# Second attention's weight loads held behind the gathered results, the last norm's gain rows on ScalarE's queue, first results scaled on arrival, and the first tile modulated ahead of the second tile's results

## What was changed

Four things. (1) SyncE issues the second attention's loads only as far as the chunks of its first two column blocks, then waits until both gathered results of tiles 0 and 1 have landed, and goes on. (2) The last norm's two rows are issued by ScalarE's queue behind expert 15's store, once VectorE has finished the norm that reads GB, ahead of the loop for further experts; SyncE no longer issues them. (3) The two gathered results of a tile have a semaphore each; ScalarE's scale waits for the first alone, and VectorE's sum for the second. (4) VectorE modulates tile 0 for the second attention before it sums tile 1's results, not after.

```diff
-        def load_chunks(e, q, m):
+        def load_chunks(e, q, m, end=None):
             while sent[0] < len(chunks):
                 n = sent[0]
+                if n == end:
+                    return
...
         def sp_attn_b(e, q):
+            for m in of["qb p0"]:
+                load_chunks(e, q, m, parts[of["qb p2"][0]][0])
+            for t in range(2):
+                q.wait_ge(*yf_in[t].at(f"m0 y {t}"))
+                q.wait_ge(*yg_in[t].at(f"m0 y {t}"))
             for blk in range(6):
...
@@ dve_norms
-                q.wait_ge(*gain_in[1].at(f"g {gain}"))
+                q.wait_ge(*(end_in.at("gains") if gain == "m1" else gain_in[1].at(f"g {gain}")))
...
@@ act_moe
+            if l == 1:
+                q.wait_ge(*dve.at("o1 x 1"))
+                for row, slot in ((A["ln_ffn_g_2"], 1), (A["ln_ffn_b_2"], 0)):
+                    e.dma_start(GB[:, slot, :], spread_rows(row[1:2, :])).then_inc(*end_in.up("gains" if slot == 0 else None, by=16))
             act_further(e, q, l)
...
         def act_add_up(e, q, l, t):
             s, ya = f"m{l}", x_pair[t % 2][0]
-            q.wait_ge(*yg_in[t % 2].at(f"{s} y {t}"))
+            q.wait_ge(*yf_in[t % 2].at(f"{s} y {t}"))
...
         def dve_add_results(e, q, l, t):
             s, (ya, yb) = f"m{l}", x_pair[t % 2]
             q.wait_ge(*act.at(f"{s} first {t}"))
+            q.wait_ge(*yg_in[t % 2].at(f"{s} y {t}"))
...
@@ pool_take
-                                         *yg_in[t % 2].up(f"{s} y {t}" if k else None, by=16))
+                                         *(yg_in if k else yf_in)[t % 2].up(f"{s} y {t}", by=16))
...
@@ dve_moe
                 dve_add_up(e, q, 0, 0)
+                dve_modulate_b(e, q, 0)
                 dve_add_results(e, q, 0, 1)
-                dve_modulate_b(e, q, 0)
                 dve_add_gated(e, q, 0, 1, 0)
                 dve_hidden_lo(e, q, "qb", 0)
...
@@ sp_moe
             sp_further(e, q, l)
-            if l == 1:
-                q.wait_ge(*dve.at("o1 x 1"))
-                sp_ffn_gains(e, q, 1, "m1")
```

More of the change, by code:

```diff
@@ L162, in build @@
         raw_in = [count(f"weight_landed{i}") for i in range(NRAW)]
-        first_in, const_in, ctx_in, fill_in, out_in = (count(n) for n in (
-            "first_landed", "consts_landed", "ctx_landed", "fill_landed", "out_landed"))
+        first_in, const_in, ctx_in, fill_in, end_in, out_in = (count(n) for n in (
+            "first_landed", "consts_landed", "ctx_landed", "fill_landed", "last_gains_landed", "out_landed"))
         bias_in, hid_in, fold_in, g1_in, g2_in = ([count(f"{n}{i}") for i in range(2)] for n in (
             "mod_bias_landed", "hidden_rows_landed", "fold_rows_landed", "attention_gate_landed", "expert_gate_landed"))
-        x_in, mod_out, gain_in, hd_out, yd_out, yd_end, xg_in, yg_in = ([count(f"{n}{i}") for i in range(2)] for n in (
-            "x_landed", "mod_stored", "gain_landed", "hd_stored", "yd_stored", "yd_last_stored", "xg_landed", "yg_landed"))
+        x_in, mod_out, gain_in, hd_out, yd_out, yd_end, xg_in, yf_in, yg_in = ([count(f"{n}{i}") for i in range(2)] for n in (
+            "x_landed", "mod_stored", "gain_landed", "hd_stored", "yd_stored", "yd_last_stored", "xg_landed",
+            "first_results_landed", "second_results_landed"))
         more_pe, more_act, more_dve, more_gate, more_up, more_down, more_xg, more_yd = (count(f"more_{n}") for n in (
@@ L1453, in dve_norms @@
                 q.wait_ge(*pool.at(f"{s} rstd {g}"))
-                q.wait_ge(*gain_in[1].at(f"g {gain}"))
+                q.wait_ge(*(end_in.at("gains") if gain == "m1" else gain_in[1].at(f"g {gain}")))
                 e.scalar_tensor_tensor(x, x, mv(g, 0), GB[:, 1, :], ALU.subtract, ALU.mult).then_inc(*dve.up())
-                q.wait_ge(*gain_in[0].at(f"b {gain}"))
+                if gain != "m1":
+                    q.wait_ge(*gain_in[0].at(f"b {gain}"))
                 q.wait_ge(*dve.last())
@@ L2430, in dve_weights @@
                 for g in range(2):
+                    q.wait_ge(*yf_in[g].at(f"m0 y {2 + g}"))
                     q.wait_ge(*yg_in[g].at(f"m0 y {2 + g}"))
```

## The program it belongs to

```python
# per layer of the second model, after the attention's residual and norm (x: tokens x 1024)
h = x * (1 + scale) + shift                    # modulation, rows from the condition
gates = two chosen experts' weights per token  # 16 experts
y = sum over e of gates[:, e] * ((silu(h @ w_gate[e]) * (h @ w_up[e])) @ w_down[e])
x = layer_norm(ALPHA * x + gate_row * y) * ln_ffn_g[l] + ln_ffn_b[l]
# next: attention of layer 1 on x * (1 + scale) + shift: h @ wqkv_b (6 blocks of 512 columns), softmax, ...
# after layer 1: x of the 256 tokens is the output
```

## Where the time went without the edit

| what | before |
|---|---|
| time, median of 3 | 2602.8 us |
| profiled execution: its own time / its span | 2598.35 us / 2596.3 us |
| mean granted TensorE clock | 0.951 |
| TensorE, VectorE, ScalarE busy share | 90%, 63%, 51% |
| TensorE busy from 1925 to 1935 us / from 1935 to 1945 us | 0.00 us / 1.94 us |
| DMA share, GB/s from 1925 to 1935 us | 0.95, 371 |
| second tile's sum of results (VectorE, line 2305, at 1938.29) | 1.27 us |
| low halves of the first tile's transposes (VectorE, line 446, two, at 1944.61) | 1.43 us |
| TensorE busy from 2560 to 2575 us | 0.00 us |
| two gain rows' loads issued by SyncE (line 1301) | 2560.07 and 2560.46 us |

### Profiler output for the unedited kernel

The page is one execution under the profiler, slowest core; times in us unless marked ns, Lnnn a source line. Parts: engine busy times, 40 slices in busy tenths (PEclk is TensorE's granted clock), DMA queues, the critical chain, the costliest instruction groups (busy, mean ns, idle before and its releaser), DMA issues. The chain is left out here.

```text
span 2596.3 us, 28832 instructions
## 1 busy us (share of the span) xinstructions
PE 2340.0 (90%) x11288; PEld 1871.6 (72%) x11288; DVE 1630.9 (63%) x2347; ACT 1330.4 (51%) x2013; POOL 152.4 (6%) x146
## 2 busy tenths in 40 slices
PE   8998889999999988999899987999958975999993
PEld 6887657888888767788776665777846854888851
DVE  5556345655555635555644577998977377899942
ACT  5555444555555535455423432877843252788830
POOL 0001000000000100000000000111112000011001
PEclk9999899999999989999999997999979987999987
DMA  7765375576676443676622357999973304899983
GB/s 259 259 220 185 125 283 172 188 250 233 212 245 226 163 175 132 203 257 231 209 81 82 131 182 274 355 363 369 373 276 97 99 1 146 315 374 361 360 295 114
DMA packets 177695, 575.81 MB, mean 222 GB/s; under 512 B 20102, under 2 KB 28742, under 8 KB 145809
## 3 DMA queue, kind: packets, MB, share of 16 engines
q1 hardware_dynamic: 153120, 504.02, 55.1%
q10 hardware_dynamic: 13776, 51.58, 5.0%
q0 software_dynamic: 10656, 18.29, 2.0%
HBM read 538.69 MB, written 55.67 MB: 229 GB/s over the span
## 5 line engine op out<-in xcount | busy, mean ns | idle before, releaser
L322 DVE TENSOR_TENSOR LO<-RAW,HI 128x1024 fp32r<-128x1024 f32 x558 | 660.0, 1222 | 203.2 <-ACT HI L308 201.6
L308 ACT ACTIVATE HI<-RAW 128x1024 fp32r<-128x1024 f32 x558 | 570.6, 1055 | 362.2 <-PE PS L380 197.5
L378 PE MATMUL PS<-HI,FR 128*128 128x512 f32 (+2 forms) x1808 | 698.9, 387 | 24.9 <-DVE FR L446 6.5
L380 PE MATMUL PS<-HI,FR 128*128 128x512 f32 (+2 forms) x1808 | 691.5, 382 | 0.0
L379 PE MATMUL PS<-LO,FR 128*128 128x512 f32 (+2 forms) x1808 | 690.8, 382 | 0.0
L308 ACT ACTIVATE HI<-RAW,SM 128x512 fp32r<-128x512 f32 (+2 forms) x576 | 361.0, 681 | 280.8 <-PE PS L380 159.3
L324 DVE SCALAR_TENSOR_TENSOR LO<-RAW,SM,HI 128x512 fp32r<-128x512 f32 (+2 forms) x576 | 379.2, 709 | 199.8 <-ACT HI L308 199.8
L378 PEld LDWEIGHTS PS<-HI,FR 128*128 128x128 f32 x1808 | 344.9, 191 | 95.6 <-issue 11.0
L380 PEld LDWEIGHTS PS<-HI,FR 128*128 128x128 f32 x1808 | 344.5, 191 | 66.4
L379 PEld LDWEIGHTS PS<-LO,FR 128*128 128x128 f32 x1808 | 345.0, 191 | 63.0
L446 DVE TENSOR_TENSOR FR<-PS,FR 128x512 fp32r<-128x512 f32 x224 | 144.0, 675 | 144.1 <-ACT FR L442 143.6
(11 more groups left out here) (311 smaller groups left out, 2304.0 us busy)
## 6 DMA issues: line engine op xcount, KB each, us to landing
RAW<-in_w_ffn_in SPq DMA_DIRECT2D x88, 1024.0 KB, 5.2
RAW<-in_w_gate SPq DMA_DIRECT2D x68, 1024.0 KB, 7.5
RAW<-in_w_up SPq DMA_DIRECT2D x68, 1024.0 KB, 6.9
RAW<-in_w_down SPq DMA_DIRECT2D x64, 1024.0 KB, 7.0
RAW<-in_w_ada SPq DMA_DIRECT2D x48, 1024.0 KB, 5.0
RAW<-in_w_ffn_out SPq DMA_DIRECT2D x44, 1024.0 KB, 4.9
RAW<-in_w_in SPq DMA_DIRECT2D x44, 1024.0 KB, 5.1
YD<-CN ACTq DMA_DIRECT2D x32, 1024.0 KB, 5.4
```

The costliest lines, as they stand in the source:

```text
L308: e.activation(HI[:, i % NSPLIT, c], raw_of(j)[:, c], ACT.Copy, scale=1.0 if g is None else g).then_inc(*hi_done.up())
L322: e.tensor_tensor(LO[:, i % NSPLIT, c], raw_of(j)[:, c], hi, ALU.subtract).then_inc(*lo_done.up())
L378: e.matmul(o, h, hi[:, j, :], start=first and k + j == 0, stop=False)
L380: x = e.matmul(o, ll, hi[:, j, :], start=False, stop=end)
```

## A guess before measuring

Both changed stretches were taken as bare chains with TensorE standing still, so cuts should reach the kernel's end. The terms 2.7 (passage, net) + 1.7 (rows) + 1.1 (scale) = 5.5 us gave 2597.3 us, range 2594.0 to 2600.5.

## On the chip

New time over old: 0.9964, so close to no change.

The changed kernel took 2593.36 us (median of 12 runs, 2588.89 to 2599.83) against 2603.25 us for the kernel before (median of 12, 2594.50 to 2611.83). The ratio is 0.9964, 95% interval 0.9951 to 0.9977.

A forecast was written before the change was run, and what follows sets the result against it.

The forecast's parts named there:

- Moving the gain rows: At the kernel's end, the last store shares the transfer engines with the two rows; moving them gives about 1.7 us.
- leaving the loop for further experts: At the last store, 6.9 us against 4.2 us in the passage: part of the difference was put down to this and stays.
- the rows would do no harm in their new place: Beside the further experts' weights, which have slack; the strongest way to slower was a 3.5 us delay there (slower: 0.05).
- The scale of the first result under the second transfer: At the kernel's end, ScalarE's scale runs while the second gathered result is still in transfer, giving another 1.1 us.
- The passage: Second attention's start, expert 15's store to the first tile's sum: held chunks 1.9 us and hidden scale 1.15 us, 3.0 together.
- holding the second attention's loads: At the second attention's start, holding two 1 MB chunks gives back 1.9 us of the first tile's wait.
- GpSimd issuing the two gathers: At the second attention's start, slower issue (1.99 against 0.96 us each) makes about 2 us of the difference and stays.
- The first tile's modulation ahead of the second tile's sum on VectorE: Second attention's start: the power saves about 1.0 us, but the 1.27 us sum now intervenes; costs about 0.3 us.
- The held loads would not be missed: In the second attention, the held chunks are needed only some 30 us later.

## Review

### Why the prediction was right in direction and too small

The main cause of the gain that the traces show is that loads which nobody was waiting for no longer run beside the small transfers that the chain is waiting for. The largest single piece is the end: with the last norm's two gain rows (512 KB each) out of the way, the last store of expert results takes 3.57 us from its issue to the gather behind it, where it took 6.94 us.

Forecast were 5.5 us (2597.3 us, 2594.0 to 2600.5); measured were 9.4 us (2593.36 us; by the interval 6.0 to 12.8), so the time fell 0.64 us below the range. The direction was right and so was the reason given for it; the step that failed is the price of the gain rows, put at 1.7 us and measured at 3.2 to 3.4 us. With 3.4 us there the same sum gives 7.2 us, and what the measured 9.4 us has beyond that is not settled. Point by point:

- Moving the gain rows, forecast 1.7 us: this is the term that was mis-sized. The 6.9 us of the last store had been set against 4.2 us in the passage from layer 0's experts to the second attention, and about 1 us of the difference was put down to leaving the loop for further experts. With the rows moved and nothing else changed, the store took 3.57 us; with the rows alone put back into the changed kernel, 6.76 us; with the rows loaded twice in the kernel before, 9.03 us. So the rows cost 3.2 to 3.4 us. Leaving the loop added nothing that can be seen: from the store's landing to the gather it was 0.9 to 1.0 us at the end with no, two or four rows, and the same in the passage, where no further expert runs. The 4.2 us taken as the undisturbed price was too high: stores in the passage took 4.1 to 6.2 us in these kernels, the one at the end with nothing beside it 3.57 us.
- That the rows would do no harm in their new place was right: issued at 2510.00 us they run while TensorE works through the first further expert, whose first products it began 2.80 us after expert 15's store both with the rows there and without them, and from the last store to the last VectorE instruction the end is 25.82 us instead of 30.39 us.
- The scale of the first result under the second transfer, forecast 1.1 us at the end: measured 1.16 us (first gather to sum 7.74 to 6.58 us), and with the split semaphore alone 7.74 to 6.67 us. Right.
- The passage, forecast 3.0 us to the first tile's sum: holding the second attention's loads alone gave 1.7 us (forecast 1.9 us; 10.4 less 6.6 less 2 is 1.8) and the split semaphore alone 1.0 us, counted from the end of the second gather's issue; both together 2.1 and 2.7 us in two kernels. Right in mechanism, slightly large. The trace shows 3.76 us for the same stretch counted from the first gather, but 1.4 us of that is GpSimd issuing the two gathers in 2.88 us instead of 4.25 us. That the prediction took to stay as it was, and the change did not bring it: with the change but for the gain rows it took 4.01 us.
- The first tile's modulation ahead of the second tile's sum on VectorE, forecast to cost 0.3 us: GpSimd's power for that tile fell from 1.53 to 0.57 us and the low halves came 0.34 us later after the sum. Right.
- The held loads would not be missed: right for the first of them, which was used 27.00 us after its issue, and ahead of whose use ScalarE waited 0.35 us for TensorE and not for the load.

The pieces that the traces show come to about 2.1 us in the passage (2.4 less 0.3) and 4.6 us at the end, 6.7 us in all, against 9.4 us measured. 6.7 us lies within the interval, and what more there may be is not settled: no run shows a further stretch that goes with the change. With the order on VectorE alone changed the kernel was 2.9 us faster by its ratio (0.9989, 0.9977 to 1.0000), while its trace shows nothing for it.

TensorE's granted clock can have a part in the rest. In the 25 us that begin 60 us after the store of layer 0's expert 15 it was 0.93 in the kernel before, 0.86 after the change and 0.80 with the loads held alone, each a mean of the two levels 1.0 and 0.5 (2.4 and 1.2 GHz). The lead of the passage shrinks there: from that store to the second tile's low halves it is 35.90 us against 38.47 us before, but to SyncE's first load of the second attention's output weights 100.40 against 101.29 us. To the store of layer 1's expert 15 it is 584.81 us against 584.76 us, so in these two traces the gain of the passage cannot be followed through to the end of the kernel. Over whole executions the mean granted clock was 0.952 in the twelve runs of the changed kernel and 0.950 in the 58 runs of the kernel before that were taken beside the experiments, and in every kernel the runs with the lower clock tended to be the longer ones. A part of that follows from the shorter idle stretches, as the clock stood at 0.50 where TensorE had no work, from 1920 to 1940 us in the kernel before; how much of the rest of the gain is clock is open.

Two rules bear on this. In "DMA: Bandwidth & Descriptors", section "Issuing engines are not separate DMA queues", the Trainium skill says that transfers started by the scalar, sync or GpSimd engine run on the same 16 DMA engines and interleave. The trace agrees: the rows were on SyncE's queue and the store on ScalarE's, and the store took 3.57, 6.7 to 6.9 and 9.03 us with none, two and four of them, so two queues did not keep them apart; no run moved the rows to another queue and left their time. In "SBUF — State Buffer", section "Who interferes with whom", the Trainium skill says that a VectorE instruction with two inputs in SBUF contends with a GpSimd instruction that reads SBUF. The trace agrees: the power took 1.53 us when the second tile's sum, itself 1.27 us, started 0.17 us ahead of it, and 0.57 us when nothing did.

### What to carry to other kernels

Where a chain waits for a small transfer, look at what else was issued in the microseconds before it, on any queue: 1 MB that nobody needed for over 25 us cost this chain 3.2 us. Give such loads a place where the engines work out of what has landed, and hold prefetches until the awaited transfers are in, if the data has slack. Price an undisturbed transfer from the place where it truly runs alone, and read one part's worth from its own stretch: runs of one kernel here spread by 8 to 19 us, and pieces of 1 to 3 us drown in that. Before a share of a wait is put down to something else, such as the leaving of a loop, see how much of it the transfer's own landing takes.

### What the runs showed of the hardware that was not expected

Work that TensorE does without any wait differs from one profile to the next. A further expert's last 16 products took 7.13 us or 8.83 us, its first 32 took 14.0 to 17.1 us, in kernels whose instructions there are the same. In the kernel before, such a row of 16 began at 2550.89 us behind a wait of 0.78 us and took 8.83 us; the view by windows shows the granted clock at 0.66 on average over these 5 us, so the lower of the two levels (1.2 GHz) for part of them, and at 1.00 (2.4 GHz) in the next:

```profile
2550.00:2555.00 5.00, 4.22 (x7) 1.81 (x7) 0.69 (x1) 0.00 (x0) 0.00 (x0) 0.66 0.02 5
2555.00:2560.00 5.00, 4.72 (x11) 1.74 (x10) 0.00 (x0) 0.24 (x1) 0.00 (x0) 1.00 0.00 0
```

The longer times differ from the short ones by 1.4 to 1.7 us, in one case by 3.1 us, as much as a whole part of this change, and they come and go without regard to the edits.

GpSimd's issue of a gather of results varied too: 0.93 to 0.96 us with VectorE idle, 0.97 to 1.99 us when it began beside work of VectorE (the splitting of weights, the modulation). The kernel before shows such a case:

```profile
1940.03 1.29 DVE L2722 SCALAR_TENSOR_TENSOR SC<-XL,SM,SC 128x1024 f32<-128x1024 f32 x1 [0.46 <-POOL SM L1447]
...
1940.18 1.99 POOL L2325 DMA_INDIRECT SC<-YD,IDX  x1 [0.19 <-issue]
```

The issue ended 0.85 us after the VectorE instruction that was running when it began (1942.17 against 1941.32). In the eight traces here 46 issues of these gathers began while a VectorE instruction ran, and every one ended 0.82 to 0.86 us after the end of that instruction. So what an issue took went with where in a VectorE instruction it began; no run moved one on purpose to test this. The 1.4 us by which the two gathers were issued more quickly in the trace after the change are of this kind: its second gather began at 1932.38 us, just as VectorE's splitting of weights had ended at 1932.36 us.
